# The opening of a hybrid encoder layer: adaLN sums in three parts, four tiles advanced together, and eight weight casts moved to ScalarE

**Profiler page.** How to read it: one execution, slowest core, us unless ns; L and a number is a source line. 1 busy time by engine, 2 the same in 40 slices (tenths; PEclk the granted TensorE clock), 3 DMA queues, 4 the chain that set the end, 5 groups by cost and what they waited for, 6 DMA issues and landing times.

```text
span 1026.9 us, 17846 instructions; the slowest of 8 cores (1020.1 to 1026.9 us)
## 1 busy us (share of the span) xinstructions
PE 973.2 (95%) x5928; PEld 480.4 (47%) x5928; DVE 552.0 (54%) x1048; ACT 409.8 (40%) x709; POOL 117.2 (11%) x188
## 2 busy tenths in 40 slices
PE   1589999999999999989999999999999999999997
PEld 1334444444444554545555554444444444444443
DVE  4653344454335757656666766555553736437243
ACT  1052354444325536353635352246244252442511
POOL 1010022122100000000001010011211212112011
PEclk9999999999999999999999999999999999999999
DMA  8985678877779798889869993536446344453342
GB/s 263 323 273 182 222 185 223 247 192 213 180 190 262 196 251 223 252 254 218 248 180 234 239 230 74 174 124 206 166 182 218 132 165 164 170 211 143 112 144 102
DMA packets 128464, 204.49 MB, mean 199 GB/s; under 512 B 82246, under 2 KB 90438, under 8 KB 121208
## 3 DMA queue, kind: packets, MB, share of 16 engines
q1 hardware_dynamic: 121608, 178.72, 57.4%
q0 software_dynamic: 6768, 24.64, 9.6%
HBM read 160.99 MB, written 50.74 MB: 206 GB/s over the span
## 4 chain that ended last, share of the span: by engine, by line
PE 90%; DMA 6%; DVE 1%; issue 1%; ACT 1%; SPq 1%; POOL 0%; DVEq 0%; POOLq 0%; ACTq 0%
PE ps L693 32%; PE ps L740 22%; PE ps L672 21%; PE ps L782 8%; DMA sb_ada<-w_ada 3%; DMA sb_T<-taps_scratch 2%; PE ps L685 2%; PE ps L702 1%; PE ps L720 1%; PE ps L658 1%; DMA sb_ada<-w_first 1%; SPq L409 0%; DVE sb_acc L961 0%; ACT sb_junk L822 0%; POOL sb_rsx L569 0%
## 5 line engine op out<-in xcount | busy, mean ns | idle before, releaser
L672 PE MATMUL ps<-sb_wa,sb_hT 128*128 128x512 bf16 x1024 | 228.4, 384 | 5.1 <-DVE sb_wa L967 3.0
L693 PE MATMUL ps<-sb_hT,sb_wb 128*128 128x512 bf16 x1024 | 233.1, 381 | 0.0
L672 PEld LDWEIGHTS ps<-sb_wa,sb_hT 128*128 128x128 bf16 x1024 | 100.6, 99 | 126.4 <-issue 12.2
L693 PEld LDWEIGHTS ps<-sb_hT,sb_wb 128*128 128x128 bf16 x1024 | 97.7, 98 | 107.5 <-issue 2.4
L740 PE MATMUL ps<-sb_wout,sb_sga 128*128 128x512 bf16 x512 | 121.0, 379 | 0.0
L740 PE MATMUL ps<-sb_wout,sb_ybt 128*128 128x512 bf16 x512 | 121.0, 379 | 0.0
L782 PE MATMUL ps<-sb_wb,sb_hT 128*128 128x512 bf16 x512 | 114.7, 379 | 0.0
L693 PE MATMUL ps<-sb_hT,sb_wg 128*128 128x512 bf16 x512 | 111.8, 379 | 0.0
L1010 DVE SCALAR_TENSOR_TENSOR sb_Gt<-sb_th,ps 128x512 bf16<-128x512 bf16 x64 | 43.9, 686 | 107.9 <-ACT sb_th L840 107.9
L926 ACT ACTIVATE sb_sgb<-ps 128x512 bf16<-128x512 f32 x64 | 38.2, 597 | 141.4 <-PE ps L693 141.4
L850 ACT ACTIVATE sb_Gp<-sb_Gw 128x336 bf16<-128x336 bf16 x128 | 94.1, 775 | 0.8 <-DMA sb_Gw<-glu_scratch 0.8
(11 more groups left out here) (73 smaller groups left out, 868.7 us busy)
## 6 DMA issues: line engine op xcount, KB each, us to landing
sb_T<-taps_scratch SPq DMA_DIRECT2D x32, 1024.0 KB, 10.5
sb_xt<-x SPq DMA_DIRECT2D x32, 512.0 KB, 7.7
sb_hT<-hT_scratch SPq DMA_DIRECT2D x16, 1024.0 KB, 9.4
sb_xres<-x SPq DMA_DIRECT2D x32, 512.0 KB, 3.5
out<-sb_xres POOLq DMA_DIRECT2D x31, 512.0 KB, 3.0
sb_Gw<-glu_scratch SPq DMA_DIRECT2D x8, 1344.0 KB, 13.7
conv_scratch<-sb_Gw SPq DMA_DIRECT2D x8, 1029.0 KB
sb_ada<-w_ada SPq DMA_DIRECT2D x16, 512.0 KB, 9.3
```

The lines of the kernel that those rows point to most:

```text
L672: mm = pe.matmul(ps[:, bs[s], :], lhsT=hT[:, (t // 4) % 2, j, (t % 4) * 128:(t % 4) * 128 + 128], rhs=wa[:, s, j, 512 * u:512 * u + 512], ...
L693: mm = pe.matmul(ps[:, b, :], lhsT=w[:, j, c * 128:(c + 1) * 128], rhs=hT[:, n % 2, j, :], start=(j == 0), stop=(j == KD - 1))
```

**Timings so far.**

| | before |
|---|---|
| median of 3 runs | 1028.27 us (1028.13 to 1029.66) |
| profiled execution, its own time | 1028.45 us |
| span in the profile, slowest core (core 2) | 1026.9 us (cores: 1020.1 to 1026.9) |
| PE busy | 973.2 us (95%) |
| PE busy in the first 100 us | 59.79 us |
| DVE, ACT, POOL busy | 552.0, 409.8, 117.2 us |
| chain that ended last, by engine | PE 90%, DMA 6%, DVE 1%, ACT 1% |
| granted PE clock, mean of core 2 | 0.995 |

**Task.**

```python
c_act = jax.nn.silu(c)
mod = einsum("bd,de->be", c_act, w_ada) + b_ada
shift, scale, gate = split(mod, 3)
h = rms_norm(x, norm_g) * (1.0 + scale[:, None, :]) + shift[:, None, :]
z = einsum("bsd,de->bse", h, w_in)
a, a_glu, a_gate, u, v, b_gate = split(z, 6)          # 1024 columns each
y_a = silu(layer_norm(depthwise_conv31(a * sigmoid(a_glu)))) * silu(a_gate)
y_b = u * (per_head_chunk_mix(layer_norm(v))) * silu(b_gate)
x = x + gate[:, None, :] * (concat([y_a, y_b]) @ w_out)
out = rms_norm(x, final_g)
```

**Patch.** w_ada is summed in three parts: shift and scale columns 0 to 511 first (8 pieces, both halves in one), then columns 512 to 767 and 768 to 1023 (4 pieces each, two rows of blocks in a piece). After each part PE reduces it and DVE makes the Gs and shiftv of its blocks. The host lays w_ada out to match; the bytes are the same. The loads have a new order, through a ring of 10 buffers: four of the weight pieces stand between the parts, and x tiles 0 to 3 come early. Tiles 0 to 3 are transposed as a group; the lower four blocks of their hT are written by ACT, the upper four are copied by ACT unscaled and later scaled in place by DVE. Units 0 to 3 advance together, two matmuls each for one weight piece, in 8 PSUM banks placed by hand, a_glu (s = 1) first. The first eight weight casts are ACT's, the other eight stay with DVE, after units 4 to 7. th has four slots instead of two. From unit 4 on the units run one by one as before, now with a_glu ahead of a.

```diff
+    pieces = [("mod", 0, j) for j in range(KD)]
+    pieces += [("w", 0, 1, 0), ("w", 0, 1, 2)]
+    pieces += [("mod", 1, jj) for jj in range(0, KD, 2)] + [("w", 0, 1, 4)]
+    pieces += [("mod", 2, jj) for jj in range(0, KD, 2)] + [("w", 0, 1, 6)]
+    pieces += [("w", 0, 0, jj) for jj in range(0, KD, 2)]
+    pieces += [("w", 1, s, jj) for s in (1, 0) for jj in range(0, KD, 2)]
+    piece_at = {piece: p for p, piece in enumerate(pieces)}
+    x_behind = {1: (0,), 3: (1,), 4: (2,), 5: (3,)}
+    x_behind[piece_at[("w", 0, 0, 2)]] = (4, 5)
+    x_behind[piece_at[("w", 0, 0, 6)]] = (6, 7)
...
+        def hT_ready(t, j):
+
+            if j < 4 and t < 4:
+                return s_low, 4 * (t // 2) + j + 1
+            if j < 4:
+                return s_hTd, 4 * (t // 2 - 2) + j + 1
+            if t < 4:
+                return s_aff, j - 3
+            return s_hTa, 4 * (t // 2 - 2) + j - 3
...
+            def load_piece(piece):
+                p = piece_at[piece]
+                if p >= NADA:
+                    sp.wait_ge(*taken(pieces[p - NADA]))
+                if piece[0] == "w":
+                    _, u, s, jj = piece
+                    src = wfirst_ap[u, s, jj // 2]
+                elif piece[1] == 0:
+                    src = wmod_ap[piece[2]].rearrange("p h c -> p (h c)")
                 else:
-                    u, s, jj = wpiece(n)
-                    sp.dma_start(out=ada[:, n % 6, :], in_=wfirst_ap[u, s, jj // 2]).then_inc(ld_ada[n % 6], 16)
+                    src = wmodq_ap[piece[1] - 1, piece[2] // 2].rearrange("p k h c -> p (k h c)")
+                sp.dma_start(out=ada[:, p % NADA, :], in_=src).then_inc(ld_ada[p % NADA], 16)
...
+            for p, piece in enumerate(pieces):
+                load_piece(piece)
+                if p == 0:
+                    sp.dma_start(out=cact[:], in_=c_d.ap()).then_inc(ld_c, 16)
+                for t in x_behind.get(p, ()):
+                    load_x(t)
...
-            def glu_unit(n):
+            def z_piece(n, s, jj):
+
                 t, u = zunits[n]
-                bs = claim(("z", n))
-                pe.wait_ge(s_hTd, 4 * (t // 2 + 1))
-                pe.wait_ge(s_hTa, 4 * (t // 2 + 1))
-                for s in range(2):
-                    for j in range(KD):
-                        if t == 0 and j % 2 == 0:
-                            pe.wait_ge(s_acc, 2 * KD + u * KD + s * (KD // 2) + j // 2 + 1)
-                        mm = pe.matmul(ps[:, bs[s], :],
-                                       lhsT=hT[:, (t // 4) % 2, j, (t % 4) * 128:(t % 4) * 128 + 128],
-                                       rhs=wa[:, s, j, 512 * u:512 * u + 512], start=(j == 0), stop=(j == KD - 1))
-                    mm.then_inc(full[bs[s]], 1)
+                b = bank(("z", n), s)
+                if jj == 0:
+                    claim(("z", n), s)
+                for j in range(jj, jj + 2):
+                    pe.wait_ge(*hT_ready(t, j))
+                    mm = pe.matmul(ps[:, b, :], lhsT=hT[:, (t // 4) % 2, j, (t % 4) * 128:(t % 4) * 128 + 128],
+                                   rhs=wa[:, s, j, 512 * u:512 * u + 512], start=(j == 0), stop=(j == KD - 1))
+                if jj == KD - 2:
+                    mm.then_inc(full[b], 1)
+
+            def first_units(s, jj):
+                pe.wait_ge(*taken(("w", 0, s, jj)))
+                for n in range(FIRST):
+                    z_piece(n, s, jj)
...
...
+            def modulation(e):
+                b, = claim(("mod", e))
+                if e == 0:
+                    pe.wait_ge(*taken(("mod", 0, KD - 1)))
+                else:
+                    pe.wait_ge(*taken(("mod", e, KD - 2)))
+                src = acc0 if e == 0 else accq[e - 1]
+                js = mod_js[e]
+                for h in range(2):
+                    for m in range(len(js)):
+                        k = len(js) * h + m
+                        mm = pe.matmul(ps[:, b, 2 * k:2 * k + 2], lhsT=src[:, h, m * 128:(m + 1) * 128],
+                                       rhs=ones_f[:, 0:2], start=True, stop=True)
+                mm.then_inc(full[b], 1)
...
-
-            for n in range(NU):
-                glu_unit(n)
+            transposes(1)
+            modulation(0)
+            for jj in (0, 2):
+                first_units(1, jj)
+            modulation(1)
+            first_units(1, 4)
+            modulation(2)
+            first_units(1, 6)
+            for jj in (0, 2, 4):
+                first_units(0, jj)
+            transposes(2)
+            first_units(0, 6)
+
+            for n in range(FIRST, NU):
+                glu_half(n, 1)
+                if n == 5:
+                    transposes(3)
+                glu_half(n, 0)
                 if n in xt_at:
                     transposes(xt_at[n])
                 if n == 27:
...
+            def xT_copy(hb):
+                b = bank(("xt", hb), 1)
+                ac.wait_ge(*filled(("xt", hb), 1))
+                ac.activation(out=hT[:, 0, 4:8, hb * 256:hb * 256 + 256],
+                              in_=psb(b)[:, 0:1024].rearrange("p (j c) -> p j c", j=4),
+                              func=AF.Copy).then_inc(s_raw, 1)
+
+            def hT_low(hb):
+                b = bank(("xt", hb), 0)
+                for j in range(4):
+                    ac.activation(out=hT[:, 0, j, hb * 256:hb * 256 + 256], in_=psb(b)[:, j * 256:j * 256 + 256],
+                                  func=AF.Identity, bias=shiftv[:, j:j + 1], scale=Gs[:, j:j + 1]).then_inc(s_low, 1)
+
+            def w_cast(piece):
+                _, u, s, jj = piece
+                ac.wait_ge(*landed(piece))
+                ac.activation(out=wa[:, s, jj:jj + 2, 512 * u:512 * u + 512],
+                              in_=ada[:, piece_at[piece] % NADA, :].rearrange("p (j c) -> p j c", j=2),
+                              func=AF.Copy).then_inc(s_wcast, 1)
+
             def tanh(n):
-                if n >= 2:
-                    ac.wait_ge(s_G, n - 1)
+                if n >= 4:
+                    ac.wait_ge(s_G, n - 3)
                 ac.wait_ge(*filled(("z", n), 1))
-                ac.activation(out=th[:, n % 2, :], in_=ps[:, bank(("z", n), 1), :], func=AF.Tanh,
+                ac.activation(out=th[:, n % 4, :], in_=ps[:, bank(("z", n), 1), :], func=AF.Tanh,
                               scale=0.5).then_inc(s_th, 1)
 
...
                 x_sq(t)
-            ac.wait_ge(s_gs, 2)
-            hT_evac(0)
+            for hb in range(2):
+                xT_copy(hb)
+            w_cast(("w", 0, 1, 0))
+            w_cast(("w", 0, 1, 2))
+            ac.wait_ge(s_gs, 1)
+            ac.wait_ge(*filled(("xt", 0), 0))
+            ac.wait_ge(*filled(("xt", 1), 0))
+            for hb in range(2):
+                hT_low(hb)
+            w_cast(("w", 0, 1, 4))
+            w_cast(("w", 0, 1, 6))
+            w_cast(("w", 0, 0, 0))
+            w_cast(("w", 0, 0, 2))
+            x_sq(4)
+            x_sq(5)
+            w_cast(("w", 0, 0, 4))
+            w_cast(("w", 0, 0, 6))
+            ac.wait_ge(s_gs, 3)
 
             for n in range(NU):
                 tanh(n)
+                if n == 3:
+                    hT_evac(2)
+                    x_sq(6)
+                    x_sq(7)
+                if n == 4:
+                    hT_evac(3)
                 if n in xt_at:
                     hT_evac(xt_at[n])
                 if n in x_at:
...
+            def ada_acc(e, k):
+                p = piece_at[("mod", e, k)]
+                ve.wait_ge(*landed(("mod", e, k)))
+                if e == 0:
+                    parts = [(k, acc0[:].rearrange("p h c -> p (h c)"), ada[:, p % NADA, :])]
                 else:
-                    ve.wait_ge(s_acc, n)
-                    ve.scalar_tensor_tensor(out=part, in0=ada[:, n % 6, :], scalar=cact[:, j:j + 1], in1=part,
-                                            op0=ALU.mult, op1=ALU.add).then_inc(s_acc, 1)
-
...
+                        ve.scalar_tensor_tensor(out=part, in0=src, scalar=cact[:, j:j + 1], in1=part,
+                                                op0=ALU.mult, op1=ALU.add).then_inc(s_acc, 1)
+                    done += 1
+
...
+            def first_scaled(e):
+                ve.wait_ge(s_raw, 2)
+                for j in mod_js[e]:
+                    ve.tensor_scalar(out=hT[:, 0, j, :], in0=hT[:, 0, j, :], scalar1=Gs[:, j:j + 1],
+                                     scalar2=shiftv[:, j:j + 1], op0=ALU.mult, op1=ALU.add).then_inc(s_aff, 1)
+
...
-            for n in range(4):
-                ada_acc(n)
+            for j in range(3):
+                ada_acc(0, j)
             x_ms(0)
-            ada_acc(4)
+            ada_acc(0, 3)
             x_scale(0)
-            ada_acc(5)
             x_ms(1)
-            ada_acc(6)
+            ada_acc(0, 4)
             x_scale(1)
-            for n in range(7, 2 * KD):
-                ada_acc(n)
-            w_cast(16)
-            w_cast(17)
+            ada_acc(0, 5)
```

(185 more changed lines are left out.)

48 lines of the change are left out of this document (16 added, 32 removed).

**Forecast.** The prediction took loads to bound the opening and PE everything from about 75 us on. Unit 8 starting near 73.3 instead of 85.0 us, 11.7 earlier, gave 1028.3 - 11.7 = 1016.6 us, range 1011.5 to 1021.

**Effect.** The edit saved 0.52% of the run time.

The kernel before took 1029.51 us (median of 6 runs beside the changed one) and the changed kernel 1024.12 us: a ratio of 0.9948, interval 0.9929 to 0.9966, so faster by 5.4 us. The forecast was 1016.6 us, in a range of 1011.5 to 1021.0. The direction was right and the size was not: the gain is under half of the 11.7 us forecast.

What follows compares the result with a forecast made beforehand.

Steps and rivals of the forecast that it cites:

- where the gain arises: Opening, until about 75 us: bound by loads; PE-bound after, so nearly all of the 11.7 us won reaches the end.
- Wrong step 1: Units 0 to 3: of their 64 matmuls, the last 40 can run from 46 us on, until about 58.
- the clock of PE: Opening: PE begins cold, 398 ns a matmul, so the last 40 matmuls of units 0 to 3 get until about 58 us.
- PE stays on the slow clock: Way to be slower: gaps between piecewise units, 104 matmuls at 0.41 us each, unit 8 near 89, 1032 us; chance of slower 0.03.
- the loads: Opening, from 5 us, about 1.6 us a piece: last w_ada (23 pieces) lands by 42, last lower weights (28) by 50.
- The sum: Opening to unit 8: units 0 to 3 until about 58, 1.5 us transposes and hT, 13.8 for units 4 to 7, giving 73.3.
- 25.1 us of waiting for x tiles: Kernel before: PE's total wait for scaled x tiles, 25.1 us, counted as idleness added to the load-bound opening.

**Why the prediction was wrong.**

**The kernel became faster because PE does units 0 to 3 in pieces, between and behind the pieces of w_ada, and it won 5.4 us instead of 11.7 mainly because the last 40 of these 64 matmuls began at 51.1 us and not at 46.** With units 0 to 3 run one after another behind the last reduction, and all else of the change in place, the kernel took 1027.1 us against 1026.7 us before the change: the gain was gone, and the convolution started 5.0 us later than in the changed kernel (308.8 against 303.8). That run removes two things at once, the 24 matmuls ahead of the last reduction and the sharing of each weight piece by four tiles, so it does not say how much each is worth; that 24 x 0.216 = 5.2 us is so close to 5.0 is in part chance, as its matmuls also began at 48.44 us, 2.6 ahead of the changed kernel's last 40, and waited 1.66 us for casts. The kernel before with only x tiles 2 and 3 loaded and scaled early took 1025.8 us against 1026.7, with the convolution at 307.6 instead of 310.3. How much of that 0.9 us is real the interval of the ratio (0.9978 to 1.0000) leaves open, but it is not the whole; the early tiles are also what lets PE work between the pieces at all.

**Right: where the gain arises.** The prediction said that the opening is bound by loads, that PE is bound from there on, and that nearly all that is won there reaches the end. On the slowest cores the opening became 5.35 us shorter and the span 5.5 us. That these two agree so well is partly luck. On the median core the opening became 6.5 us shorter and the kernel only 5.4 faster: some 0.6 us is given back in the later stages, and there PE also waits 0 to 5.6 us for the load of the convolution's taps, differently on each core, before and after. In a second execution of the changed kernel the core that opened last (306.0 us) was not the slowest (1017.1 us, the slowest took 1020.2).

**Wrong step 1, the one that counts: "the last 40 matmuls from 46 us on".** They began at 51.08 us on the slowest core. The prediction took the landing of the last w_ada piece (42 us) and added 4 us for everything behind it. What stands there is a chain of hand-offs, each engine working in order: PE did its first 16 matmuls from 33.80 to 40.51 us (forecast 32 to 38) and only then the reduction of part two; DVE waited 1.58 us for it, made Gs, scaled two blocks, and then did the last six half-width steps back to back, 0.85 us from start to start, until 47.76; PE reduced them in 1.85 us, DVE made Gs and scaled again. With seven of the eight half steps of parts two and three cut to 64 columns, the last 40 matmuls began at 47.85 us and the convolution 2.5 us earlier.

**Half right: the clock of PE.** The prediction gave the last 40 matmuls 12 us, part of it at the slow clock, and they took 12.6 (from 51.08 to 63.69, with 0.9 us of transposes among them). It named "PE stays on the slow clock" as the way to lose. A part of that came true. PE stopped between the small groups, and the granted clock stood at 0.50, the lower of its two levels (1.2 GHz), from 45 to 55 us on cores 1 and 5; these two started the convolution at 305.6 and 305.9 us, and core 2, which had 0.84 and 0.80 in those windows, at 302.6. What the prediction left out is that the slow clock also stretches the hand-offs ahead of the 40. With 56 unused matmuls in the waits, the clock stayed at 1.00 there. The eight matmuls between parts two and three then took 2.00 us instead of 3.10 and the last reduction 1.00 instead of 1.85, the last 40 matmuls began at 48.69 and took 10.1 us, and the convolution started at 300.7 us. The kernel took 1019.3 us, faster than before by 0.73% (interval 0.47 to 0.99) where the change alone gives 0.52% (0.34 to 0.71). These intervals overlap; the traces tell the two apart. In the one comparison on the same chip, with the sums cut as well, 1019.2 to 1019.6 us stand against 1021.7 to 1022.3 for the changed kernel. The Trainium skill says in "TensorE: Matmul & The Clock Gate", section "HAM oscillation — how this bites in real kernels", that where a group of matmuls is shorter than the DMA wait behind it, PE throttles again during the wait and the next group starts slow. This trace agrees only in part. A group behind a wait did run slow, but the wait was for DVE and short: on core 5 the clock fell between 40 and 45 us (0.84 in that window), where PE had waited 1.34 us between 7.5 and 3.10 us of work, and it stayed at 0.50 through the next wait, of 2.15 us, until 55.

**Miscounted: the loads.** The prediction let the last lower weights land as the 28th transfer, by 50 us. Tiles 4 and 5 stand before them, so they are the 30th; 5 + 30 x 1.6 gives 53, and the cast of the last piece waited for its load until 53.5 to 54.2 us in the changed kernel and in each of its variants. In the sum this cost little, as the 40 matmuls had been given until 58: with the clock kept up and the sums cut, units 0 to 3 ended at 56.65 + 1.89 = 58.5 us. But it limits what can still be won. With the clock kept up, with the sums cut and with both, the convolution started at 300.7, 301.3 and 300.5 us, and with both the chain runs through that load, and PE waits 1.45 us for the last piece and for the tanh that ACT does behind its cast. Whether tiles 4 and 5 behind the weights would lower this floor was not run.

**The sum, set right**, on the slowest core of each kernel. Unit 8 was forecast at 73.3 us and began at 72.54 + 2 x 3.46 = 79.5, so 6.2 us late. Of these, 5.1 us are the start of the last 40 matmuls (51.08 for 46), 0.6 their run (12.6 for 12) and 0.5 the transposes and hT of tiles 4 to 7 (15.8 for 15.3 from the end of unit 3 to unit 8). From the forecast gain of 11.7 us that leaves 5.5, and the kernel gained 5.4. With the clock kept up and the sums cut together, unit 8 began at 67.39 + 6.91 = 74.3 us: on these cores 5.2 of the 6.2 us were held by the slow clock and the series of sums, which act on the same chain and do not add, and 1.0 us was not to be had even then. On the median core the same two are worth 3.3 us (303.8 - 300.5); in both windows from 45 to 55 us only cores 1 and 5 had 0.50.

**Misread: 25.1 us of waiting for x tiles.** The prediction took PE's total wait for scaled x tiles as idleness that the change could remove. It hardly moved (24.9 us after). In the kernel before, its longest single wait was 19.8 us, at the start, with nothing else for PE to do. Total idle time by releaser does not say how much of it can be won.

**What to carry to other kernels.**

In an opening bound by loads, number every transfer in its queue before giving a landing time, and look for the last one that the next block of work needs: it sets a floor under that block, however the work of the engines ahead of it is arranged. When work is split so that two engines hand parts to each other, follow the parts engine by engine, each in its own order, since a small reduction can sit behind a batch of unrelated matmuls. And where PE works in short groups between waits, price the groups at its slow clock; matmuls with no use, in waits that are there anyway, brought back about 3 us of opening here, of which some 2 to 2.5 us showed in the time.

**What the runs showed of the hardware.**

- The granted clock in the windows is not to be read alone at the start of a kernel: from 35 to 40 us it says 1.00 on core 5 of the changed kernel, but the 16 matmuls there take 6.71 us (419 ns each), as at the lower level, where the same matmul takes 216 ns later.
- How long the clock stays low differs from core to core in one execution: 0.50 in both windows from 45 to 55 us on cores 1 and 5, 0.84 and 0.80 on core 2. The start of the convolution spread over 3.3 us after the change, over 1.7 before, and over 1.3 with the unused matmuls.
- The same f32 multiply-add of DVE takes 751 ns over 512 columns and 1283 over 1024.
- The granted clock fell here although the waits of PE were shorter than its work: on core 5 of the changed kernel 7.5 us of matmuls, a wait of 1.34, 3.10 us of matmuls, a wait of 2.15; granted were 0.84 from 40 to 45 us and 0.50 from there to 55.
